# Turns ahead of the products, v normalised by ScalarE, paired pooling sums, and low parts ahead of y

**Profiler page.** How to read it: one execution, slowest core, us unless ns; L and a number is a source line. 1 busy time by engine, 2 the same in 40 slices (tenths; PEclk the granted TensorE clock), 3 DMA queues, 4 the chain that set the end, 5 groups by cost and what they waited for, 6 DMA issues and landing times.

```text
span 134.6 us, 1717 instructions; the slowest of 8 cores (132.2 to 134.6 us)
## 1 busy us (share of the span) xinstructions
PE 102.8 (76%) x619; PEld 92.2 (68%) x619; DVE 102.9 (76%) x194; ACT 58.1 (43%) x89; POOL 40.4 (30%) x46
## 2 busy tenths in 40 slices
PE   0636269829999999999999999949953992999400
PEld 0425059728999999999999889838843771989300
DVE  0695344789898988998889999999940699089992
ACT  4366451571926446342999660483300360300310
POOL 2035000000000000000037499899995000003871
PEclk9999999975799999999999999995999599599995
DMA  2999999999999999998999999996930000000224
GB/s 53 257 321 174 404 375 341 326 348 360 334 358 321 358 343 336 280 379 141 273 352 347 342 338 331 341 331 110 323 123 0 0 0 0 5 2 0 76 80 156
DMA packets 6719, 31.43 MB, mean 234 GB/s; under 512 B 763, under 2 KB 1063, under 8 KB 4535
## 3 DMA queue, kind: packets, MB, share of 16 engines
q1 hardware_dynamic: 6656, 31.30, 72.0%
q10 hardware_dynamic: 55, 0.02, 0.1%
HBM read 30.27 MB, written 1.05 MB: 233 GB/s over the span
## 4 chain that ended last, share of the span: by engine, by line
PE 45%; POOL 19%; DVE 16%; DMA 9%; ACT 3%; issue 2%; SPq 2%; DVEq 1%; POOLq 0%; ACTq 0%
PE banks L760 14%; PE banks L762 14%; PE banks L761 13%; DMA w_float<-in_w_a 9%; POOL xa_over_window L361 6%; POOL sum_a L342 6%; DVE w_ada L559 3%; POOL sum_b L342 3%; POOL pooled_less_x L347 3%; PE banks L893 2%; DVE x_norm L656 2%; DVE w_low L535 2%; DVE z_stats L659 2%; DVE x_norm L668 2%; DVE gate_b L655 1%
## 5 line engine op out<-in xcount | busy, mean ns | idle before, releaser
L760 PE MATMUL banks<-h_high,w_high 128*128 128x256 f32 (+1 forms) x128 | 37.8, 295 | 0.7 <-DVE w_low L530 0.5
L762 PE MATMUL banks<-h_high,w_low 128*128 128x256 f32 (+1 forms) x128 | 37.0, 289 | 0.0
L761 PE MATMUL banks<-h_low,w_high 128*128 128x256 f32 (+1 forms) x128 | 37.0, 289 | 0.0
L559 DVE SCALAR_TENSOR_TENSOR w_ada<-w_ada,c_row 128x1024 f32<-128x1024 f32 x24 | 30.0, 1276 | 1.4 <-DMA w_ada<-in_mods 1.4
L760 PEld LDWEIGHTS banks<-h_high,w_high 128*128 128x128 f32 x128 | 25.3, 198 | 1.4 <-DVE w_low L530 0.7
L530 DVE TENSOR_TENSOR w_low<-w_float,w_high 128x1024 fp32r<-128x1024 f32 (+1 forms) x20 | 20.0, 1008 | 7.3 <-ACT w_high L394 7.3
L761 PEld LDWEIGHTS banks<-h_low,w_high 128*128 128x128 f32 x128 | 25.3, 197 | 0.4
L762 PEld LDWEIGHTS banks<-h_high,w_low 128*128 128x128 f32 x128 | 25.1, 196 | 0.0
L353 POOL TENSOR_TENSOR v_rstd<-v_var_eps,minus_half 128x4 f32<-128x4 f32 x2 | 2.9, 1470 | 57.4 <-DVE v_var_eps L590 57.4
L760 PE MATMUL banks<-w_high,y_high 128*128 128x512 f32 (+1 forms) x40 | 15.8, 395 | 4.7 <-DVE w_low L535 2.5
L394 ACT ACTIVATE w_high<-w_float 128x1024 fp32r<-128x1024 f32 (+1 forms) x20 | 17.1, 880 | 3.0 <-DMA w_float<-in_w_a 3.0
(11 more groups left out here) (94 smaller groups left out, 150.8 us busy)
## 6 DMA issues: line engine op xcount, KB each, us to landing
w_ada<-in_mods SPq DMA_DIRECT2D x11, 1024.0 KB, 12.4
w_float<-in_w_a SPq DMA_DIRECT2D x6, 1024.0 KB, 11.0
w_float<-in_w_b SPq DMA_DIRECT2D x12, 512.0 KB, 10.8
w_float<-in_w_a SPq DMA_DIRECT2D x4, 512.0 KB, 11.7
x<-in_x SPq DMA_DIRECT2D x2, 512.0 KB, 6.1
w_ada<-in_mods SPq DMA_DIRECT2D x2, 512.0 KB, 8.8
w_ada<-in_rows SPq DMA_DIRECT2D x2, 512.0 KB, 6.0
out<-x_norm SPq DMA_DIRECT2D x3, 256.0 KB, 2.1
```

Of the source, the lines that this page charges most:

```text
L559: vec.scalar_tensor_tensor(out=block_of, in0=block_of, scalar=1.0, in1=c_row[:, :], op0=ALU.mult, op1=ALU.mult, accum_out=total).then_inc( ...
L760: mm(to, sh, mh, start=start, stop=False, **check)
L761: mm(to, sh, ml, start=False, stop=False, **check)
L762: return mm(to, sl, mh, start=False, stop=stop, **check)
```

**Starting point.**

| what | us |
|---|---|
| measured, median of 3 | 137.39 (136.58 to 137.56) |
| profiled execution, its own time | 136.55 |
| its span on the slowest core | 134.6 |
| busy in the span: TensorE products | 102.8 |
| busy: VectorE | 102.9 |
| busy: ScalarE | 58.1 |
| busy: GpSimd | 40.4 |
| chain that ended last: TensorE | 45% |
| chain: GpSimd | 19% |
| chain: VectorE | 16% |
| chain: DMA | 9% |

**Computes.**

```python
mod = silu(c) @ w_ada + b_ada
shift, scale, gate = split(mod, 3)
h = layer_norm(x) * (1 + scale) + shift          # x: 2048 x 1024, float32
xa, ga, u, v, gb = split(h @ w_in)               # five times 512 columns
# group A: 4 groups of 128 channels, windows 2, 4, 8, 16
pooled = causal_window_mean(xa) - xa             # the first tokens divide by a smaller count
ya = (pooled @ w_pool[g]) * pool_scale * silu(ga)
# group B: chunks of 128 tokens, 4 heads of 128
v = layer_norm(gelu(v)) * sgu_ln_g + sgu_ln_b    # per head
yb = gelu(u) * (tril(w_sgu) @ v + b_sgu) * silu(gb)
y = concat(ya, yb) @ w_out
out = layer_norm(2 ** 0.25 * x + gate * y) * ln_g + ln_b
```

**Patch.** All turns of x are done ahead of the first product. ScalarE instead of VectorE normalises v (eight operations of 128 columns), with an offset that VectorE works out. b_sgu lands as one row and is spread to all partitions by a product with ones, where a DMA spread it before. The halo mask becomes the scale of ScalarE's copy, and GpSimd sums two groups in one instruction where their levels agree. VectorE forms the low parts of units 9 and 10 and one gate sum ahead of y of group A, and that of unit 11 ahead of the last gate sum; ScalarE's high part of unit 10 moves ahead of y too.

```diff
+            def pool_level(groups, level):
+                shift = 1 << level
+                lo = HALO - (WINDOWS[groups.stop - 1] - 2 * shift)
+                src, dst = (XS if level == 0 else S[(level - 1) % 2]), S[level % 2]
+                pool_steps.then(pool, gp.tensor_tensor(dst[:, groups, lo:], src[:, groups, lo:],
+                                                       src[:, groups, lo - shift:COLS - shift], ALU.add))
+            def pool_finish(first):
+                sums, groups = S[first], slice(first, G, 2)
+                heads = sums[:, groups, HALO:2 * HALO]
+                pool_steps.then(pool, gp.tensor_tensor(heads, heads, count_fix[:, groups, :], ALU.mult))
+                gp.tensor_tensor(pooled[:, groups, :], sums[:, groups, HALO:], X[:, groups, :], ALU.subtract)\
+                    .then_inc(groups_pooled, 1)
...
-            for nth, g in enumerate(XA_GROUPS):
-                pool.wait_ge(xa_copied, nth + 1)
-                gp.tensor_scalar(XS[:, g, 0:HALO], XS[:, g, 0:HALO], keep[:, 0:1], None, ALU.mult)\
-                    .then_inc(halo_masked, 1)
-                pool.wait_ge(halo_masked, nth + 1)
-                pool_group(nth, g)
+            pool.wait_ge(xa_copied, 2)
+            pool_level(slice(2, 4), 0)
+            pool_level(slice(2, 4), 1)
+            pool_level(slice(2, 4), 2)
+            pool_level(slice(3, 4), 3)
+            pool.wait_ge(xa_copied, G)
+            pool_level(slice(0, 2), 0)
+            pool_level(slice(1, 2), 1)
+            for first in range(2):
+                pool_finish(first)
...
+            def v_norm_of(j):                                  # ScalarE
+                act.wait_ge(v_offset, j + 1)
+                for h in range(G):
+                    head = gv[:, j, h * P:(h + 1) * P]
+                    last = nc.scalar.activation(head, head, ACT.Identity, bias=voff[:, j, h:h + 1], scale=vrs[:, j, h:h + 1])
+                last.then_inc(v_normed, 1)
...
+            act.wait_ge(bs_summed, 1)
+            nc.scalar.activation(bsB[:, :], bank[:, BS_BANK, :], ACT.Copy).then_inc(bs_spread, 1)
...
             high_b(2)
+            v_norm_of(0)
             act.wait_ge(gb_done, 1)
             for pair in range(PAIRS):
                 nc.scalar.activation(sgb[:, pair, :], bank[:, GB_BANK + pair, :], ACT.Silu).then_inc(gb_silu, 1)
+            v_norm_of(1)
...
-                nc.scalar.activation(XS[:, g, :], bank[:, XA_BANK[g], 0:COLS], ACT.Copy, scale=1.0 / WINDOWS[g])\
+                nc.scalar.activation(XS[:, g, 0:HALO], bank[:, XA_BANK[g], 0:HALO], ACT.Identity, scale=kept[:, g:g + 1])
+                nc.scalar.activation(XS[:, g, HALO:], bank[:, XA_BANK[g], HALO:COLS], ACT.Copy, scale=1.0 / WINDOWS[g])\
                     .then_inc(xa_copied, 1)
...
             high_b(9)
+            high_b(10)
             y_high_of(0)
             y_high_of(1)
-            high_b(10)
             high_b(11)
...
-            def v_norm_of(j):
+            def v_offset_of(j):                                # VectorE
 
                 dve.wait_ge(v_rstd, j + 1)
-                for h in range(G):
-                    head = gv[:, j, h * P:(h + 1) * P]
-                    last = vec.tensor_scalar(head, head, vmv[:, j, h, 0:1], vrs[:, j, h:h + 1], ALU.subtract, ALU.mult)
-                last.then_inc(v_normed, 1)
+                vec.scalar_tensor_tensor(out=voff[:, j, :], in0=vmv[:, j, :, 0], scalar=-1.0, in1=vrs[:, j, :],
+                                         op0=ALU.mult, op1=ALU.mult).then_inc(v_offset, 1)
...
             low_b(8)
+            low_b(9)
+            gate_of(3, 0)
+            low_b(10)
             for pair in range(PAIRS):
                 y_pool(pair)
             y_low_of(0)
             y_low_of(1)
-            low_b(9)
-            gate_of(3, 0)
+            low_b(11)
             gate_of(3, 1)
...
-            low_b(10)
-            low_b(11)
...
+            pe.wait_ge(ones_ready, 1)
+            pe.wait_ge(rows_landed, 16)
+            mm(bank[:, BS_BANK, :], ones[0:1, :], bs_row[:, :], start=True, stop=True).then_inc(bs_summed, 1)
...
-            for half in range(2):
-                pe.wait_ge(x_normed, half + 1)
-                for k in range(half * G, half * G + G):
-                    turn(0, k)
-            pe.wait_ge(x_normed, 3)
-            for k in range(G):
-                turn(1, k).then_inc(x_turned, 1)
+            for j in range(TILES):
+                for half in range(2):
+                    pe.wait_ge(x_normed, 2 * j + half + 1)
+                    for k in range(half * G, half * G + G):
+                        last = nc.tensor.transpose(bank[:, k, tile_cols(j)], xn[:, j, k * P:(k + 1) * P], ident[:, :])
+                        if j == TILES - 1:
+                            last.then_inc(x_turned, 1)
...
                 if k == 0:
-                    pe.wait_ge(x_normed, 4)
-                    turn(1, 4).then_inc(x_turned, 1)
-                    turn(1, 5).then_inc(x_turned, 1)
                     pe.wait_ge(x_copied, 2 * TILES)
...
-                    turn(1, 6).then_inc(x_turned, 1)
-                    turn(1, 7).then_inc(x_turned, 1)
```

**Predicted.** It took the late turns to bound the first phase and GpSimd's chain, then VectorE, the second: 137.4 - 4 (turns) - 5.7 (sums and order) = 127.7 us, range 123.7 to 131.8 us.

**Effect.** Change in run time: -5.2%.

The changed kernel took 131.89 us, median of 4 runs (129.1 to 133.25), against 137.2 us for the kernel before: a ratio of 0.9484, 95% interval 0.9376 to 0.9592. That is 5.2% less, or 7.1 us of 137.2. In some executions one die runs at a lower granted clock, which lifts the median; the ratio leaves those out, and the undisturbed runs took 129.1 to 130.8 us. Run again, beside the last two experiments, it took 131.45 us, with a ratio of 0.9596 (0.9523 to 0.9668). The forecast was 127.7 us with a range of 123.7 to 131.8; 0.9484 of 137.2 us is 130.1 us, 2.4 us above the forecast.

What follows compares the result with a forecast made beforehand.

Steps and rivals of the forecast that it cites:

- the last turns held up copy, split and modulation: First phase: turns between the first products make ScalarE's copy wait 4.37 us; without them VectorE's next modulation comes 3.5 to 4 us earlier.
- the clock would stay up: First phase: TensorE's granted clock, 0.53 for 6 us after a 2.58 us wait, should stay up with all turns first.
- this gives about 4 us: First phase: all turns first saves about 4 us, not all of wait and clock, as weight transfers run at full DMA share.
- ScalarE would give back what VectorE sheds in normalising v: Second phase: 2.5 us of normalising leave VectorE, but ScalarE hands over the next high part about as much later.
- VectorE, not GpSimd, would then set the start of y: Second phase: VectorE limits the gain; low parts and a gate sum, about 3.5 us, fill its wait; y_pool near 102.7, old time scale.
- the window sums would end 5 to 6 us earlier relative to the first phase: Second phase, GpSimd: without four masking multiplies and with paired sums, starting some 4 us later, they end 5 to 6 us earlier.
- 5 to 6 us come from sums and order: Second phase: shorter sums, filled wait and only one low part and one gate sum after y before the gate rows: 5 to 6 us.
- it could take 139 us if paired sums ran as slowly as the worst ones: Slower case: ScalarE's eight extra operations delay copies and high parts, and paired GpSimd sums stay slow: about 139 us; slower had chance 0.02.
- b_sgu's spreading costs nothing: Before the first weights land: the spreading of b_sgu sits there and costs nothing.

Runs made afterwards that it cites:

- the last two experiments: Changed kernel with single window sums, masks and old low-part order put back: 133.82 us; changed kernel with half of w_ada's columns not transferred for k = 3 to 7: 130.29 us.

**Why the prediction was right in direction and too high in the gain.**

- **Main cause.** The kernel became 5.2% faster (4.0% in a second measurement) by two things. Turning all of x ahead of the first product lets VectorE form the second k-tile's h_low (the low part of h) 3.9 us earlier (3.1 in the second measurement), and about 2 us of that reach the end: with only these turns put back the kernel took 132.0 us where it took 129.9 on the same chip. And around y of group A the shorter window sums on GpSimd and the low parts moved ahead of y save 2.4 us together: with both put back the kernel took 133.8 us where the changed one took 131.45 on the same chip. Of the 5.5 us gained there (136.94 less 131.45) that leaves about 1 us that no run isolated.
- **That the last turns held up copy, split and modulation, and that the clock would stay up: right.** h_low of k = 1 starts at 23.9 us on the median core instead of 27.7, and the granted clock between 24 and 60 us is 1.00 instead of 0.91 on the slowest core. The low clock itself cost nothing in this stretch: in the kernel before, VectorE took 36.0 us from the second h_low to the last on all eight cores, at granted clocks from 0.91 to 1.00.
- **That this gives about 4 us: the term that was mis-sized.** With the turns alone put back the kernel took 132.0 us, a ratio of 0.9747 to the kernel before where the changed one has 0.9484 and 0.9596: about 2 us, not 4. The step that failed was to see the transfers at a full DMA share and still to carry the whole lead to the end. From the second h_low to the last, VectorE took 36.0 us before the change and 37.2 after it (37.9 in the second measurement), and ScalarE, which had waited 19.2 us for VectorE's modulation and 3.0 for weights, now waits 3.9 and 19.0. With half of the w_ada columns left out of five transfers VectorE took 36.9 us instead of 37.9, and the kernel 1.2 us less. That shows the transfers as the cause of about half of the loss; the rest stays open. The core moved 333 GB/s between 24 and 60 us after the change and 341 before, so being ready sooner brought no byte sooner. By the Trainium skill (HBM Reference, Specifications (TRN2)) a core has about 358 GB/s effective when it shares the domain; the traces lie a little under that.
- **That ScalarE would give back what VectorE sheds in normalising v: right.** With v normalised by VectorE again the kernel took 129.87 us, within what the changed one takes (129.1 to 130.8, and 131.45 in a second measurement). VectorE's 2.46 us came back as a wait of 1.86 us for the next high part.
- **That VectorE, not GpSimd, would then set the start of y: right, but later than forecast.** y of group A was forecast at 98.7 us (102.7 on the old scale less 4) and starts at 101.7 on the slowest core. The first 0.4 us are the first phase's; by the time VectorE reaches unit 3 it is 1.4 us late, and from there to y it needs 25.7 us where the forecast had 24.2. In that stretch its operations run beside GpSimd's and are longer than they were priced: one low part takes 2.30 us where others take 1.21. That is read from the trace; no run took GpSimd away.
- **That the window sums would end 5 to 6 us earlier relative to the first phase: missed, without harm.** They end at 97.3 us instead of 103.0 on the slowest core. Of these 5.7 us, 3.6 are the first phase's, so 2.1 remain. GpSimd's chain took 20.6 us where it took 27.2, but started 4.5 us later relative to the first phase. It still ended 4.4 us before VectorE came to y.
- **That 5 to 6 us come from sums and order: too high.** The first piece of z leads by 7.2 us on the slowest core and v's statistics by 3.6 of these, so 3.6 us remain, of which 2.4 are shown for sums and order. The start of y was to come 2 us earlier relative to the first phase, and came 0.6 us later: from v's statistics to y the kernel took 37.1 us before and 37.7 after. All that was gained lies behind the start of y, from there to the first piece of z, where it took 13.0 us and now takes 8.7. The forecast also treated the waiting time as a gap that low parts can fill at no cost. With only the single window sums back, these low parts ran beside GpSimd and its chain took 26.8 us; with the old order as well, 24.3. Against the kernel before, the ratio was 0.983 with the single sums back, 0.987 with the old order back and 0.977 with both back. Their intervals overlap and they come from two chips, so no more can be said than that neither part shows a gain in the kernel's time without the other.
- **That it could take 139 us if paired sums ran as slowly as the worst ones: did not happen.** The forecast showed no working for that number. The new chain of sums took 20.6 us where the old took 27.2.
- **That b_sgu's spreading costs nothing** was not tested by itself.

**What to carry to other kernels.**

Before a lead of one engine is carried to the end, look at whether the transfers had any slack. At a full DMA share an earlier start turns into a wait for data, and only what the transfers were behind by is gained. When a wait is closed, look at both of its ends: shortening what is waited for and moving work into the gap showed no gain in time alone here and 2.4 us together, and work moved into the gap made the awaited operations longer. On many cores, compare the slowest core with the median core: with the old order put back the median core lost 1.3 us and the slowest 4.0, behind a wait of TensorE after which the granted clock fell on some cores only.

**What the hardware showed.**

- **A 16-column multiply on GpSimd took 4.04 us beside a busy VectorE and 0.33 us in VectorE's wait.** In the kernel with sums and order put back, ScalarE's later hand-over leaves VectorE idle for 1.31 us, and the first mask falls into that:

```profile
76.79 0.33 POOL L364 TENSOR_SCALAR xa_over_window<-xa_over_window,sgu_pool_count_keep 128x16 f32<-128x16 f32 x1 [5.07 <-ACT xa_over_window L500]
```

```profile
77.67 1.25 DVE L551 TENSOR_TENSOR w_low<-w_float,w_high 128x1024 fp32r<-128x1024 f32 x1 [1.31 <-ACT w_high L407]
```

  The Trainium skill (SBUF — State Buffer, Who interferes with whom) says that a VectorE instruction with two SBUF inputs and a GpSimd instruction that reads SBUF lock each other out. The trace agrees: in the kernel before, the same multiply lies beside an unbroken row of such instructions. No run changed the lock alone.
- **The same wait of TensorE, 2.67 us, was followed by the lower clock on one core (0.50) and by none on another (1.00)** of one execution, with the same instructions. This was the changed kernel with the old order of low parts. All eight cores had the wait. From the statistics of v to the first piece of z the cores took 44.8 to 48.0 us, with the granted clock behind the wait at 1.00 on the three fastest and at 0.50 on the two slowest. The wait alone does not spread the cores: with the single sums back as well, all eight had it too, and over four runs the slowest core was 1.3 us longer than the median core, where here it was 3.8. Nor is the changed kernel free of such waits: it waits 1.4 to 2.6 us for the low parts of y.
- **The same kernel's first phase differed between two measurements.** From the second h_low to the last it took 37.2 us in one and 37.9 in the other (median of the cores, whose ranges of 37.2 to 37.6 and 37.8 to 38.9 do not overlap), at 333 and 329 GB/s between 24 and 60 us on the slowest core. Why is open.
